# A hybrid mixer with a mixture of experts on eight cores: the delta rule's TensorE program written as two loops instead of sixteen unrolled steps

### What does this kernel compute?

```python
def step(S, xs):
    q_c, k_c, u_c, w_c, qk_c, gl_c = xs
    v_new = u_c - jnp.einsum('bhcd,bhde->bhce', w_c, S)
    o_c = jnp.einsum('bhcd,bhde->bhce', q_c, S) + jnp.einsum('bhcs,bhse->bhce', qk_c, v_new)
    S = S * jnp.exp(gl_c)[..., None, None] + jnp.einsum('bhcd,bhce->bhde', k_c, v_new)
    return S, o_c

_, o = lax.scan(step, jnp.zeros((B, H, Dk, Dv), jnp.float32), xs)
```

### Which lines change?

TensorE's sixteen unrolled steps become a first step, a loop over steps 1 to 9, a loop over steps 10 to 14 (these also transpose finished output, `pe_head`), a last step and a tail. Each loop body is one step. The chunk's place in Q, K, V and QKT is computed from the loop's counter in registers. Since a looped wait must compare with a constant, TensorE subtracts from each semaphore what it has waited for (`take`); waits that others imply are dropped, and some engines signal once where they signalled four times. `pe_dv` for the next chunk moves behind the fourth power sum, `pe_head` behind the fifth; ScalarE copies `PT[1]` ahead of `act_em`. The update of the state after the last chunk, which nothing reads, is left out on all engines.

```diff
-            for t in range(NTC + 1):
...
+            pe_step(e, chunk_bytes(0), first=True, head=False, last=False)
+            with e.Fori(1, 10) as t:
+                pe_step(e, chunk_regs(e, t), first=False, head=False, last=False)
+            with e.Fori(10, NTC - 1) as t:
+                pe_step(e, chunk_regs(e, t), first=False, head=True, last=False)
+            pe_step(e, chunk_bytes(NTC - 1), first=False, head=True, last=True)
...
+        def take(e, name, n):
+
+            e.wait_ge(S[name], n).then_inc(S[name], -n)
...
+        def chunk_regs(e, t):
+
+            a = At()
+            a.at = [e.snap(t * 256), e.snap((NTC - 1) * 256 - t * 256)]
+            a.before = [e.snap(a.at[0] - 256), e.snap(a.at[1] + 256)]
+            a.vals = [e.snap(a.before[0] * 4), e.snap(a.before[1] * 4)]
+            a.qkt = e.snap((t - 1) % 2 * 1024)
+            a.in_regs = True
+            return a
+
+        def cols(flat, start):
+
+            return flat[:, bass.ds(start, 256)].bitcast(BF16)
...
+        def done_with(e, a, op, k):
+
+            if a.in_regs:
+                e.free_register(bass.RegisterHandle(op.ins.ins[k].regref, e.engine))
...
+            for c in CX:
+                pe_power_sum(e, c, 4)
+            if not last:
+                for d_ in range(2):
+                    pe_dv(e, d_)
+            for c in CX:
+                pe_power_sum(e, c, 5)
+            if head:
+
+                for i in range(2):
+                    pe_head(e, i)
...
-        def pe_kq(e, d_, t):
+        def pe_kq(e, d_, a, first):
             c = CX[d_]
...
+            if not first:
+                take(e, "du_rv" + c.d, 6)
+                e.wait_ge(S["du_pt" + c.d], 8)
             for h in range(4):
-                op = e.matmul(v4(c.b1)[:, h, :], KT[:, h, ns], KT[:, h, ns], start=True, stop=True)
+                k_h = cols(KTB, a.at[d_] + h * 2 * T)
+                op = e.matmul(v4(c.b1)[:, h, :], k_h, k_h, start=True, stop=True)
+                if h == 3:
+                    op.then_inc(S["du_kq" + c.d], 1)
+                done_with(e, a, op, MOVING)
+                op = e.matmul(v4(c.b0)[:, h, :], k_h, cols(QTB, a.at[d_] + h * 2 * T), start=True, stop=True)
+                done_with(e, a, op, MOVING)
+                done_with(e, a, op, STATIONARY)
             op.then_inc(S["du_kq" + c.d], 1)
...
-        def pe_s2(e, d_, u):
+        def pe_s2(e, d_, a):
             c = CX[d_]
-            n = chunk_of(u, d_)
-            ns = slice(n * 128, (n + 1) * 128)
-            e.wait_ge(S["ds_by" + c.d], 2 * u + 2)
-            if u > 0:
-                e.wait_ge(S["ds_b" + c.d], u)
+            take(e, "ds_by" + c.d, 2)
+            take(e, "ds_b" + c.d, 1)
             for h in range(4):
                 op = e.matmul(v4(c.b2)[:, h, :], c.YWT[:, h, :], SBF[:, c.c4 + h, :], start=True, stop=True)
             op.then_inc(S["ds_p" + c.d], 1)
             for h in range(4):
-                op = e.matmul(v4(c.b3)[:, h, :], QT[:, h, ns], SBF[:, c.c4 + h, :], start=True, stop=True)
+                op = e.matmul(v4(c.b3)[:, h, :], cols(QTB, a.before[d_] + h * 2 * T), SBF[:, c.c4 + h, :], start=True, stop=True)
+                done_with(e, a, op, STATIONARY)
             op.then_inc(S["ds_p" + c.d], 1)
...
-                if t > 0:
+                if 0 < t < NTC:
                     for c in CX:
                         u = t - 1
                         e.wait_ge(S["ds_s" + c.d], u + 1)
...
+                    for c in CX:
+                        e.wait_ge(S["du_pm" + c.d], 8 * t + 6)
+                        e.activation(out=c.PT[1], in_=vR(c.b0), func=AF.Copy).then_inc(S["du_pt" + c.d], 1)
                     if t + 1 < NTC:
                         for c in CX:
                             act_em(e, c, t + 1)
```

More of the change, by code:

```diff
@@ L73 @@
 du_ug0 du_ug1 du_dv0 du_dv1 du_em0 du_em1 du_ems0 du_ems1 du_kq0 du_kq1 du_ak0 du_ak1
[L74 to L77, removed]
+du_r10 du_r11 du_qt0 du_qt1 du_pm0 du_pm1 du_pt0 du_pt1 du_rm0 du_rm1 du_rv0 du_rv1 ds_y0 ds_y1
+ds_by0 ds_by1 ds_ek0 ds_ek1 ds_p0 ds_p1 ds_yv0 ds_yv1 ds_vn0 ds_vn1 ds_d0 ds_d1 ds_o0 ds_o1
+ds_m0 ds_m1 ds_s0 ds_s1 ds_b0 ds_b1 do_st0 do_st1 do_acc0 do_acc1
+on_sq on_v on_g on_rt on_tr on_cp
 wo_in op_mm op_h n2_sq n2_rt n2_v n2_bf n2_tr n2_cp rt_lg rt_v rt_ex rt_p
 wgu_in0 wgu_in1 wgu_in2 wd_in0 wd_in1 wd_in2 pre_done
-tk_pt tk_tr tk_v tk_c tk_n tk_st tk_sc tk_pv
+tk_v
 st_h0 st_h1 st_h2 st_h3 st_x0 st_x1 tk_val e_oh e_lst e_idx e_rows0 e_rows1 e_tr e_xg e_h e_sg e_ht e_dn e_ys e_yd sc_rows
@@ L83 @@
 """.split()
+AGAIN = {"tk_pt": "du_ug0", "tk_tr": "du_ug1", "tk_c": "du_ak0", "tk_n": "du_ak1",
+         "tk_st": "du_r10", "tk_sc": "du_r11", "tk_pv": "do_st0"}
 def build_nc():
@@ L122, in build_nc @@
         S = {n: es.enter_context(nc.semaphore(n)) for n in SEM_NAMES}
+        S.update({n: S[of] for n, of in AGAIN.items()})
         cst = {n: sb("k_" + n, [128, 128], F32) for n in CONST_NAMES if not n.startswith("neg")}
@@ L203, in build_nc @@
         VTOK = view(OFF_C + 16 * K, [128, NTC, H, 128], BF16)
+        QTB, KTB, VTB = (view(o_, [128, 8192], BF16).bitcast(mybir.dt.uint8) for o_ in (OFF_B, OFF_B + 16 * K, OFF_C + 16 * K))
         ZS = view(OFF_D, [128, NTC, 512], BF16)
@@ L246, in make_ctx @@
             c.PT = [rr[:, 2 * i:2 * i + 2, :].rearrange("p a (b c) -> p (a b) c", c=64) for i in range(2)]
+            c.QKB = view(o[0], [128, 1024], BF16).bitcast(mybir.dt.uint8)
             qkt = [tv(BF16) for _ in range(7)]
@@ L469, in pe_delta @@
             for d_ in range(2):
-                pe_dv(e, d_, 0)
-            for t in range(NTC + 1):
-                if t < NTC:
-                    for d_ in range(2):
-                        pe_kq(e, d_, t)
-                if t > 0:
[L476 to L536, removed]
-                for h in range(4):
-                    op = e.transpose(pb16(c.b3)[:, h * 128:(h + 1) * 128], OGB[i][:, h * 128:(h + 1) * 128], identb[:, :])
-                op.then_inc(S["on_tr"], 1)
@@ L541, in pe_dv @@
-        def pe_dv(e, d_, t):
+                e.sem_inc(S["ds_b%d" % d_], 1)
+            for d_ in range(2):
[6 more added lines that the diff above has]
+            pe_step(e, chunk_bytes(NTC - 1), first=False, head=True, last=True)
@@ new lines, in pe_delta @@
+            tail = chunk_bytes(NTC)
+            for d_ in range(2):
+                take(e, "du_rv%d" % d_, 6)
+                pe_s1(e, d_, tail)
+            for d_ in range(2):
+                pe_s2(e, d_, tail)
+            for d_ in range(2):
+                take(e, "ds_vn%d" % d_, 1)
+                pe_o2(e, d_, tail)
+            for p in (6, 7):
+                for i in range(2):
+                    e.wait_ge(S["do_acc%d" % i], NTC)
+                    if p == 7:
+                        e.wait_ge(S["on_cp"], 14)
+                    pe_head(e, i)
@@ new lines, in take, with chunk_bytes @@
+        def take(e, name, n):
+            e.wait_ge(S[name], n).then_inc(S[name], -n)
+        class At:
+            pass
+        def chunk_bytes(t):
+            a = At()
+            a.at = [chunk_of(t, d_) * 256 for d_ in range(2)]
+            a.before = [chunk_of(t - 1, d_) * 256 for d_ in range(2)]
+            a.vals = [chunk_of(t - 1, d_) * 1024 for d_ in range(2)]
+            a.qkt = ((t - 1) % 2) * 1024
+            a.in_regs = False
+            return a
+        def chunk_regs(e, t):
+            a = At()
+            a.at = [e.snap(t * 256), e.snap((NTC - 1) * 256 - t * 256)]
[3 more added lines that the diff above has]
+            a.in_regs = True
+            return a
@@ new lines, in cols, with pe_step @@
+        def cols(flat, start):
+            return flat[:, bass.ds(start, 256)].bitcast(BF16)
+        MOVING, STATIONARY = 0, 1
+        def done_with(e, a, op, k):
+            if a.in_regs:
+                e.free_register(bass.RegisterHandle(op.ins.ins[k].regref, e.engine))
+        def pe_step(e, a, first, head, last):
+            for d_ in range(2):
+                pe_kq(e, d_, a, first)
+            if not first:
+                for d_ in range(2):
+                    pe_s1(e, d_, a)
+            for c in CX:
+                take(e, "du_ak" + c.d, 1)
+                for h in range(4):
+                    op = e.transpose(v4(c.b1)[:, h, :], c.AK[:, h, :], ident[:, :])
+                op.then_inc(S["du_pm" + c.d], 1)
+            for c in CX:
+                pe_square(e, c)
+            if not first:
+                for d_ in range(2):
+                    pe_s2(e, d_, a)
+            for c in CX:
+                pe_power_sum(e, c, 1)
+            if not first:
+                for d_ in range(2):
+                    pe_ds(e, d_)
+            for c in CX:
+                pe_power_sum(e, c, 2)
+            if not first:
+                for d_ in range(2):
+                    pe_o2(e, d_, a)
+            for c in CX:
+                pe_power_sum(e, c, 3)
+            for c in CX:
```

(161 more changed lines are left out.)

3 lines of the change are left out of this document (removed).

### Where does the old version spend its time?

One profiled execution on the slowest core, in us unless ns is written; L12 is line 12 of the kernel. 1 busy time (PEld: TensorE's weight loads), 2 busy tenths in 40 slices (PEclk: granted clock), 3 DMA queues, 4 the chain that ended last, 5 costly groups with the idle time before them and its releaser, 6 DMA issues.

```text
span 2215.7 us, 40457 instructions; the slowest of 8 cores (2186.8 to 2215.7 us)
## 1 busy us (share of the span) xinstructions
PE 1545.8 (70%) x15254; PEld 1118.7 (50%) x15377; DVE 867.6 (39%) x1839; ACT 644.4 (29%) x1291; POOL 432.8 (20%) x408
## 2 busy tenths in 40 slices
PE   1666777978878875874398767575857757758762
PEld 1322435866767764553276545454545545545541
DVE  2699674755556656345422102110211202211015
ACT  4567652433433443232121101010101101111105
POOL 1144004433333442011011101010111101111000
PEclk9978898989999987886599888788878978877776
DMA  8989997087486475977579999999999999999988
GB/s 200 118 100 120 112 112 90 3 92 82 60 88 87 59 86 120 210 233 147 111 182 168 229 169 228 177 223 178 217 190 212 224 177 218 230 177 220 175 157 325
DMA packets 90381, 349.38 MB, mean 158 GB/s; under 512 B 6224, under 2 KB 13264, under 8 KB 82512
## 3 DMA queue, kind: packets, MB, share of 16 engines
q0 software_dynamic: 73056, 297.97, 80.2%
q1 hardware_dynamic: 17136, 48.81, 6.4%
HBM read 517.85 MB, written 100.66 MB: 279 GB/s over the span
## 4 chain that ended last, share of the span: by engine, by line
PE 53%; another core or an unknown queue 15%; DVE 9%; issue 9%; ACT 6%; DMA 5%; SPq 1%; POOL 1%; DVEq 0%; ACTq 0%; POOLq 0%
PE ps L757 19%; PE ps L737 10%; PE ps L586 5%; DVE arena L1116 3%; PE ps L592 3%; PE ps L368 2%; DMA h_rows<-arena 2%; PE ps L547 2%; DMA h_rows<-arena,idx 1%; PE ps L659 1%; PE ps L422 1%; PE ps L668 1%; PE ps L724 1%; DMA arena<-h_rows 1%
## 5 line engine op out<-in xcount | busy, mean ns | idle before, releaser
L757 PE MATMUL ps<-arena 128*128 128x256 bf16 x4096 | 557.7, 297 | 266.1 <-DVE arena L1412 171.4
L757 PEld LDWEIGHTS ps<-arena 128*128 128x128 bf16 x4096 | 430.6, 106 | 395.6 <-issue 290.0
L1412 DVE TENSOR_TENSOR arena<-arena,ps 128x256 bf16<-128x256 f32 x256 | 107.5, 420 | 633.5 <-ACT arena L1036 633.5
L737 PE MATMUL ps<-arena 128*128 128x512 bf16 x929 | 252.7, 395 | 44.0 <-DMA arena<-wdn 32.4
L1036 ACT ACTIVATE arena<-ps 128x256 f32<-128x256 f32 x256 | 96.4, 383 | 596.5 <-PE ps L757 596.5
L586 PE MATMUL ps<-arena 64*64 64x128 f32 (+1 forms) x2560 | 160.9, 265 | 25.3 <-issue 18.5
L368 PE MATMUL ps<-arena 128*128 128x512 bf16 x498 | 136.2, 430 | 59.2 <-ACT arena L811 34.5
L737 PEld LDWEIGHTS ps<-arena 128*128 128x128 bf16 x1024 | 103.1, 101 | 120.1 <-issue 57.0
L586 PEld LDWEIGHTS ps<-arena 64*64 64x64 f32 x2560 | 130.5, 142 | 43.1 <-issue 39.1
L1116 DVE SCALAR_TENSOR_TENSOR arena<-arena,cw 128x2048 f32<-128x2048 f32 x48 | 135.9, 2832 | 9.4 <-ACT arena L813 4.8
L1431 DVE TENSOR_SCALAR arena<-ps,gate 128x512 f32<-128x512 f32 x32 | 22.5, 746 | 271.9 <-DMA h_rows<-arena,idx 270.3
(11 more groups left out here) (244 smaller groups left out, 2230.6 us busy)
## 6 DMA issues: line engine op xcount, KB each, us to landing
arena<-wgu POOLq DMA_DIRECT2D x22, 4096.0 KB, 71.7
arena<-wdn POOLq DMA_DIRECT2D x22, 2048.0 KB, 76.8
pre_gu<-wgu POOLq DMA_DIRECT2D x10, 4096.0 KB, 43.6
arena<-pre_gu POOLq DMA_DIRECT2D x10, 4096.0 KB, 71.3
pre_dn<-wdn POOLq DMA_DIRECT2D x10, 2048.0 KB, 59.7
arena<-pre_dn POOLq DMA_DIRECT2D x10, 2048.0 KB, 70.6
arena<-x SPq DMA_DIRECT2D x32, 512.0 KB, 10.3
h_rows<-arena SPq DMA_DIRECT2D x16, 512.0 KB, 11.1
```

The costliest lines, as they stand in the source:

```text
L737: op = e.matmul(pf(jc * 2 + half), HTT[:, fc, jc * 128:(jc + 1) * 128], WDN[u % 3][:, fc % 8, half * 512:(half + 1) * 512], start=(fc == 0 ...
L757: op = e.matmul(pf(hb)[:, gu * 256:(gu + 1) * 256], WGU[u % 3][:, gu, dc, (fc % 8) * 128:(fc % 8 + 1) * 128], XG[e_ % 2][:, dc, :], start= ...
L1412: e.tensor_tensor(out=HTT[:, fc, :], in0=SGs[fc % 2][:, :], in1=pf(4 + fc % 2)[:, 256:512], op=ALU.mult).then_inc(S["e_ht"], 1)
```

### How long did it take before?

| what | us |
|---|---|
| time, median of 3 runs | 2237.95 (2233.12 to 2259.16) |
| time of the profiled execution | 2217.36 |
| its span on the slowest core (core 0) | 2215.7 |
| the delta rule's stage on core 0 | 343 to 880 of the span |
| TensorE matmuls busy, whole span | 1545.8 (70%) |
| TensorE matmuls busy, 343 to 880 | 429.7 |
| VectorE busy, 343 to 880 | 332.4 |
| ScalarE busy, 343 to 880 | 214.1 |

### What was expected?

TensorE was taken to set the pace in the delta rule's stage, matmuls busy 430 of 537 us. The terms 77 + 7 + 5 - 25 = 64 us, 55 of them carried to the end, gave 2183 us, range 2135 to 2285.

### What happened to the run time?

Run time went down by 1.1%.

The changed kernel takes 2212.71 us (median of 7 runs, 2208.06 to 2257.26), the kernel before 2235.74 us (median of 7 runs beside it): 23 us or 1.1% less, ratio 0.9892 with a 95% interval of 0.9869 to 0.9916. The profiled execution took 2210.14 us; its slowest core is core 5 with a span of 2208.4 us.

The account below looks back on a forecast made before the run.

Parts of the forecast that it names:

- The main cause of the gain: Delta rule's stage: TensorE's pauses are instruction blocks held up behind weight copies; a loop body fetched once and kept on chip removes them.
- The strongest way to slower: Looped steps: every jump back refetches the body, 3.7 us or more in each of 14 passes; about 2310 us; slower by over 2%: 0.20.
- up to 77 us: Delta rule's stage: gain from removed fetch pauses, some 11 steps disturbed by weight copies at 7 us each.
- the price of the addresses: Looped steps: some fifty address calculations each, partly issued while TensorE waits, cost 1 to 2 us a step, about 25 us.
- the clock: Steps beside a weight copy: granted clock 0.90 against 1.00 in quiet ones; its part was said to be discounted, without a size.
- The 7 us for moving the transposes of finished output behind the fifth power sum: Delta rule's stage: transposing finished heads later removes most of 7.5 us of waiting for VectorE, counted as 7 us.
- the 5 us for the shorter chain at power sum 5 and the missing last update: Delta rule's stage: the shorter chain and the state update left out at the end may together give 5 us.
- the prediction's discount, from 64 to 55 us: Kernel's end: of 64 us summed, 55 carried, since later stages start loads earlier but share the memory with eight cores.

### Why was the prediction right and wrong?

The kernel became 23 us faster as the difference of two larger effects: as a loop, TensorE's program no longer waits for instruction packets beside the weight copies, worth 76 us of the delta rule's stage, and the addresses that the loop must compute took 48 us back.

The main cause of the gain was named rightly. TensorE's program is fetched in packets of 16 KB over a DMA queue, and beside a weight copy the engine stood still for mostly 2 to 4 us at a time, in the midst of matmuls that waited for no signal. On core 0 of the kernel before, the stage has 21 such pauses of over 1 us, and in 20 of them an instruction packet was on its way. As a loop the body is fetched once: the packets fell from 128 to 80, and none was fetched in 230 us of the first loop. The strongest way to slower, a body that is fetched again at each jump, is refuted by that. (Its time of about 2310 us was summed a little low: 2238, 14 pauses of 3.7 and 25 make 2315.) The Trainium skill, "Runtime: NRT & Kernel Launch", section "Instruction fetch mechanics", gives TensorE 128 KiB for instructions, refilled in blocks of 16 KiB, and says that a jump out of the fetched window forces a fetch. The trace agrees with the size: a body of about 4 packets, 64 KB, stayed. The same section calls that window one of 2 pages; if a page is a block of 16 KiB, a jump back over 4 packets would have to fetch, and here the trace decides: the jumps fetched nothing.

The size of that gain came out right too, in part by luck. It was put at up to 77 us (some 11 disturbed steps at 7 us). In the trace of before, core 0 has nine looped steps of over 30 us, and they are on average 8.9 us longer than quiet ones: both factors were off and cancel. With the loops unrolled again, and so with constant addresses, the stage took 549.2 us; with the loops and without address calculations 472.8 us, which is 76 us less; since the stage of the kernel before, unrolled too, varied by 14 us between two traces, the 76 us are no more certain than that.

The step that failed is the price of the addresses: "1 to 2 us a step, for they are issued partly while TensorE waits: about 25 us over 14 looped steps". They cost 48 us: the stage took 521.1 us with them and 472.8 us with constant addresses, 3.4 us for each of 14 looped steps; the whole kernel went from 0.9892 to 0.9680 of the time before. The argument that they are partly hidden was false where the costly ones stand. The first products of a step, K with K and K with Q, come right behind a wait for the last results of the step before, so no matmul is queued ahead that could cover the operations between them: those 16 matmuls took 3.1 us instead of 1.3. Constant addresses for these 16 alone brought a step from 29.4 to 26.7 us, and the kernel to 0.9732. The 32 of 57 calculations that were left cost 1.0 us a step, less for each than at the head; that fits work that is partly hidden. It is not shown that the wait alone makes the difference, since the head also has more calculations for a matmul (26 for 16, against 31 for 24).

A part that the prediction had only on the side of the gain, the clock, worked against it as well. (It said that its sum discounts the clock, but the 7 us a step, 35 against 28 us, were read at a granted clock of 0.90 and 1.00 and hold it.) Before, TensorE ran at half clock after some of the fetch pauses: on core 0 a pause of 2.5 us ended at 464.0 us, and the granted clock was 0.50 from 464.2 to 467.4. With the change it did so in the head of the steps, after the sparse first products and a pause of 0.47 us. The stretch from 495 to 500 us of core 0, which holds such a head, reads so after the change (PEclk is the third number from the right):

```profile
495.00:500.00 5.00, 4.71 (x32) 3.95 (x32) 4.23 (x13) 1.53 (x3) 1.04 (x1) 0.50 0.94 107
```

0.50 is the lower of the two levels, 1.2 of 2.4 GHz. Eight transposes took 1.91 us there, and 1.06 us in the loop whose head has constant addresses and which ran the same step at 1.00. But where the transposes were short TensorE then waited 0.40 us for ScalarE, so from the first transpose to the first product behind them it is 1.89 against 1.46 us: in this head the clock made some 0.4 of the 2.7 us a step, and the 16 products with the pause in them 1.8 us.

Two small terms were wrong. The 7 us for moving the transposes of finished output behind the fifth power sum were not there to be had: of the 7.5 us that these transposes waited for VectorE before, 5.67 us stand in one wait behind the last step, which the move does not touch, and 1.8 us are left. And the 5 us for the shorter chain at power sum 5 and the missing last update do not show: the kernel with all of the change but the loop took 1.0054 of the time before (1.0011 to 1.0097). Whether it is slower at all is open; its stage took 549.2 us, and the kernel before 533.8 and 548.0 us in two traces, so the disturbed steps' own spread may be enough.

What is won in the stage reached the end about whole: 48 us in the stage, from the addresses, were 47 us at the end. By the two ratios' intervals that is good to some 13 us, so the prediction's discount, from 64 to 55 us, is neither shown nor refuted. Put together: 76 us for the fetch, nothing for the order, less 48 us for the addresses make 28 us. Measured were 20 us in the stage (541 us, the mean of two traces of before, less 521.1) and 23 us in the time. The 8 us between are what the unrolled kernel's stage took over that mean (549.2 less 541), less than the spread of 14 us.

### What carries over to other kernels?

Where an engine pauses by "issue" in a run of instructions that wait for nothing, and only beside heavy DMA, look at the instruction queue: a loop whose body stays on the chip takes the fetch away, and with it the pauses, and here that was worth 76 us. A loop's price is not read from the count of its address operations: here 25 fewer at the head of the step, behind a wait and close together, gave back 2.7 us and the clock, while 32 amid other matmuls cost 1.0 us. Before a loop is judged, run it once with constant addresses; the difference is what could still be won.

### What did the runs show of the hardware?

The weight copies by themselves cost TensorE nothing: a step with nothing to fetch takes 25.70 us at a DMA share of 0.03 and of 1.00. What the disturbed steps of 32 to 41 us took beyond a quiet one came by the fetch and what followed from it: unrolled, with the same constant addresses, one such step took 38.6 us.

The first pass of a loop is dear where it falls beside a copy. The first pass of the second loop took 38.3 us on core 0, its later ones 30.7 to 31.7. TensorE's timeline there, after the change:

```profile
656.60 0.56 PE L655 MATMUL ps<-arena 64*64 64x64 f32 x11 [3.07 <-issue]
666.19 0.58 PE L655 MATMUL ps<-arena 64*64 64x64 f32 x5 [3.28 <-issue]
```

Each pause encloses a q8 packet of the trace (654.1 to 655.5 and 663.5 to 665.3 us); three such packets were fetched between 645 and 672 us. A packet takes 1.4 to 1.9 us there and the pause over 3 us; what holds the engine for the rest was not looked into.
